# A hybrid attention and long-convolution encoder layer: scores as three fp16 products, and attention groups combined two tiles at a time

## The chip, the core and the metric

One core of a Trainium2 chip runs one program. The metric is device microseconds (us) of one execution. Engines are named as in the profile: PE is TensorE's matmul side and PEld its weight load, DVE is VectorE, ACT is ScalarE, POOL is GpSimd, SP is SyncE, which here only issues DMAs.

## The reference, cut to what matters

The layer takes a prompt of 1024 tokens and a sample of 512 tokens, width 1024, with the same weights. Of its parts only the attention matters here: 3 groups (window and dilation 128/1, 512/4, 2048/16) of 8 heads with 64 channels. Each group gives, for each token and head, an output and the logarithm of its softmax denominator, and the three groups are weighted with a softmax over these logarithms.

```python
logits = jnp.einsum('brnqhd,brnkhd->brnhqk', qb, kb) * (hd ** -0.5) + bias
logits = jnp.where(valid[:, None], logits, NEG_INF)
m = jnp.max(logits, axis=-1, keepdims=True)
p = jnp.exp(logits - m)
den = jnp.sum(p, axis=-1)
o = jnp.einsum('brnhqk,brnkhd->brnqhd', p, vb) / den
lse = m[..., 0] + jnp.log(den)
...
wts = jax.nn.softmax(jnp.stack(lses), axis=0)
attn = jnp.einsum('gbsh,gbshd->bshd', wts, jnp.stack(outs))
```

Inputs, weights and outputs are fp32.

## The kernel before, in words

Everything is in one block with one instruction stream per engine, written out by hand, and semaphores between them. The large projections are computed as three fp16 products: a factor is split into a high and a low fp16 part, and high x high, high x low and low x high are summed in PSUM (`split_product`). The scores of the attention are the exception: their factors q and k are fp32, and so are the tables of the long convolution.

**Stages.** Projection of the convolution's input (to about 500 us), attention (about 500 to 1320 us), long convolution (to about 1820 us), then the gates, the branches and the output projection (to the end).

**Attention stage.** There are 6 half groups H (4 heads each). Each has 12 tiles of q and k (`NQK`, 128 channels x 512 tokens) and 6 or 7 tiles of v. A tile is 24 matmuls, in 8 parts of 3 (`project`, L1386); tiles alternate between PSUM banks 0 and 1. ScalarE's `evacuate` (L1732) copies each finished tile to SBUF with its scale; for q and k that is an fp32 write into `qt` or `kt`. A half group is 24 steps N (12 query tiles, 2 steps each, a step is 2 heads), 144 steps in all. The tiles of the next half group are projected between the steps of the present one: `PARTS` (L521) lists the parts of each step, 6 or 7 in most of them, 4 in the last two of a half group, 2 or 3 in the last half group, none in its last 6 steps. `MIX` (L520) lists which tile ends in which step: in each of the first five half groups 12 of the 24 steps end a q or k tile. In the last half group only v tiles are left.

The order on each engine in step N, which is what sets the waits:

- PE: if N is odd, `score_pair` (L1407) for steps N+1 and N+2, 4 fp32 matmuls of 64 channels (2 channel blocks x 2 heads, the heads on rows 0 to 63 and 64 to 127); `turn(N)` (L1426), transposes of the probabilities; `value(N-1)` (L1438); the parts of step N.
- ACT: `copy(N)` (L1767) of the transposes; `evacuate` for the tile of `MIX[N-1]`; `prob(N+1)` (L1755), two Exp with their sums; every second step `result`; then fp16 copies for the filter pieces (L1793).
- DVE: `scored(N+1)` (L2139): bias added (L2155) and maximum (L2161); then `look_ahead` (L2164) for the tile of `MIX[N-1]`; then `pieces` (L2193), work for the later convolution that is spread over these steps.
- POOL: all-reduces of the weights' maxima, `load_bias`, and the DMA of each finished result.

The weight blocks (1024 x 256) are split during these steps. Tables `SCALE`, `LOW` and `LARGEST` (L881) tie this to tiles, about three of each per half group: at a `LARGEST` tile DVE takes a block's maximum (`w_max`, L828), at a `SCALE` tile DVE finds the power of two (`w_power`, L851 to L865) and ACT rounds the block to its high part (`w_hi`, L847) *ahead of* its evacuation, at a `LOW` tile DVE computes the low part (`w_low`, L872). In half groups 0 and 1 the `SCALE` tiles end in steps 4, 18 and 21; in 2 and 3 in steps 5, 16 and 21; in 4 in steps 5 and 16. All are q or k tiles. A tile with both `LOW` and `LARGEST` ends in step 19 (half groups 0 and 1) or 18 (2 and 3). The key width of a score is 256, but 128 in the sample part of the middle group and in the whole last group.

**Combination of the groups.** After the convolution, for each of 12 tiles of 128 tokens (loop at L2429): DVE takes the smallest negated maximum over the groups and the differences (L2437 to L2441), ACT takes Exp (`combine`, L1890), DVE works out the weights (L2443 to L2451) and the weighted sum of the three outputs (L2457, L2464, L2457, L2468), and for the tile before it the product with the gate (`gate`, L2390). PE transposes each result (`T` in `MSEQ`, L1608), between gate projections of 24 matmuls, one behind each transpose and six ahead of the first. POOL loads the groups' outputs (`load_og`, L1214) into two buffers, each load behind the end of the tile two before it. Between tiles DVE also splits weight blocks (behind tiles 2 and 5) and takes maxima and low parts of the gated result (behind tiles 4, 5, 6, 8, 9 and 10).

Of the kernel before, what the change touches and what calls it, by code (L numbers as in the profile page):

```python
# [26 lines left out]
P = 128  # L27
# [6 lines left out]
HD = 64  # L34
# [229 lines left out]
def build(nc, ins, cst, y_p, y_s):  # L264
# [9 lines left out]
    with ExitStack() as ctx:  # L274
# [81 lines left out]
        qt, kt, bwt = [], [], []  # L356
# [13 lines left out]
        stat = [cols[:, 2 * HH * i:2 * HH * i + 2 * HH] for i in range(6)]  # L370
        relb = small[:, 4 * NT:4 * NT + 3 * HEADS]
# [55 lines left out]
        def hg16(a, n):  # L427
# [4 lines left out]
        ogt = [mem[:, MERGED + i * 6 * OW:MERGED + (i + 1) * 6 * OW].rearrange("p (g a c) -> p g a c", g=3, a=2) for i in range(2)]  # L432
        GSC = MERGED + 12 * OW
        wts = [mem[:, GSC + 64 * i:GSC + 64 * i + 64] for i in range(2)]
        cmb = [mem[:, GSC + 128 + 2 * AW * i:GSC + 128 + 2 * AW * (i + 1)].rearrange("p (a c) -> p a c", a=2) for i in range(2)]
# [16 lines left out]
            a_score a_biased a_max a_prob a_pT a_ptcopied a_ov a_oevac f_gen f_gen_used f_ge f_up f_pq f_maxed f_alled ld_bound ld_ke ld_ko ld_ftab16  # L452
# [70 lines left out]
        def unit(N):  # L523

            H, n = N // STEPS, N % STEPS
            return H, H // 2, n // 2, n % 2

# [567 lines left out]
        def _(pool):  # L1095
# [59 lines left out]
            for b in range(2):  # L1155
                for c in (0, COL_P + SP, COL_S + SS):
                    pool.memset(kt[b][:, :, c:c + PADC], 0.0).then_inc(S["pads_ok"], 1)
# [56 lines left out]
            def load_og(t):  # L1214
                pool.dma_start(ogt[t % 2], og_d[:, P * t:P * t + P, :, :].rearrange("g p a c -> p g a c")).then_inc(ld_og[t % 2], 16)

            for i in range(NI):
# [10 lines left out]
                if o == 1:  # L1228
                    pool.wait_ge(S["f_post"], 2 * (i + 1))
                    if i + 1 == NI:  # L1230
                        for sl in range(3):
                            pool.wait_ge(ot_out[sl], 16 * ot_count(6 * NT - 1))
                        load_og(0)
                        load_og(1)
# [10 lines left out]
            for t in range(2, NT):  # L1245
                pool.wait_ge(S["g_cmb"], t - 1)
# [36 lines left out]
        def _(pe):  # L1283
# [102 lines left out]
            def project(H, m, u):  # L1386
# [20 lines left out]
            def score_pair(n):  # L1407
# [3 lines left out]
                if N % STEPS == 0:  # L1411
                    pe.wait_ge(S["a_evac"], SEQ[H, NQK - 1] + 1)
# [54 lines left out]
            pe.wait_ge(S["a_evac"], len(TILES))  # L1467
            pe.wait_ge(S["a_ptcopied"], NSTEP)
# [128 lines left out]
            for n, (kind, x, s) in enumerate(MSEQ):  # L1597
# [9 lines left out]
                for j in range(4):  # L1607
                    mm = pe.transpose(ps[:, n % 8, P * j:P * j + P], cmb[x % 2][:, 0, P * j:P * j + P], ident)  # L1608
# [31 lines left out]
        def _(act):  # L1640
# [91 lines left out]
            def evacuate(H, m):  # L1732
# [5 lines left out]
                if kind == 2:  # L1738
                    dst = vring[:, 2 * v_slot(H, i):2 * v_slot(H, i) + 2, :]
                    src = src.rearrange("p (a c) -> p a c", a=2)  # L1740
                else:
                    j, s = i // NSP, i % NSP
                    seq = 0 if s < 2 else 1
                    r = stride(g, seq)
                    if g == 0 and kind == 1:
                        dst = kt[H % 2][:, j, SPANS[s]:SPANS[s] + BANK]
                    else:

                        i0 = BANK * s // r if seq == 0 else 0
                        buf = (qt, kt)[kind][H % 2][:, j, TOK0[seq]:TOK0[seq] + LENS[seq]]  # L1750
                        dst = buf.rearrange("p (r i) -> p r i", r=r)[:, :, i0:i0 + BANK // r]
                        src = src.rearrange("p (i r) -> p r i", r=r)
                act.activation(dst, src, ACT.Copy, scale=descale[b]).then_inc(S["a_evac"], 1)
# [136 lines left out]
            def combine(t):  # L1890
                act.wait_ge(S["g_sc"], 2 * t + 1)
                act.activation(wts[t % 2][:, 8:32], wts[t % 2][:, 8:32], ACT.Exp).then_inc(S["g_exp"], 1)  # L1892
# [17 lines left out]
            for n, (kind, x, s) in enumerate(MSEQ):  # L1910
                if n in (3, 5):
                    combine(n // 2 - 1)
                if kind == "T":
# [7 lines left out]
                    if x + 2 < NT:  # L1921
                        combine(x + 2)
# [54 lines left out]
        def _(dve):  # L1977
# [161 lines left out]
            def scored(N):  # L2139
# [6 lines left out]
                if N % STEPS == 0:  # L2146
                    dve.wait_ge(ld_bias[H % 2], 16 * (H // 2 + 1 if H < 4 else 4))
                dve.wait_ge(S["a_score"], N + 1)
# [6 lines left out]
                dve.tensor_tensor(l[:, :, c0:c1], ps[:, 2 + N % 2, :].rearrange("p (x c) -> p x c", x=2)[:, :, c0:c1], bias,  # L2155
                                  ALU.add).then_inc(S["a_biased"], 1)
# [6 lines left out]

            def look_ahead(H, m):  # L2164
                prepare(H, m, lambda b: w_power(dve, chain, settle, b), lambda b: w_low(dve, b), lambda b: w_max(dve, b))
# [36 lines left out]

            for slot, tile in enumerate(FILL[0]):
# [433 lines left out]
```

## Time and profile before

| what | value |
|---|---|
| median of 3 runs | 2629.17 us (2629.15 to 2629.83) |
| the profiled execution's own time | 2635.06 us |
| its span, first to last instruction | 2633.3 us |
| PE busy | 2522.2 us (96% of the span) |
| DVE busy | 1616.7 us (61%) |
| ACT busy | 938.1 us (36%) |
| POOL busy | 478.6 us (18%) |
| mean granted clock of TensorE | 0.984 |

Busy time of PE is to be read with care, since matmuls overlap and their ends are modelled: the start of one group and the start of the next say more than durations. In a timeline a group of equal instructions has its first start, the time to its last end, and their number; in brackets stands how long the engine was idle ahead of it, and for whom.

### The profile page before, as it was taken

To read this page: it belongs to the slowest core of one execution; us is meant where nothing else is said; L and a number is where in the kernel's file an instruction comes from. 1 tells how busy PE (TensorE), PEld (TensorE's weight loads), DVE (VectorE), ACT (ScalarE), POOL (GpSimd) and SP (SyncE) were. 2 spreads that over 40 slices of the span, in tenths; PEclk is the share of its full clock that TensorE was granted. 3 is DMA by queue.
4 is the path that set the end of the run, shared out by engine and by line. 5 is a ranking of instruction groups with operands and counts; after the bars stand their busy time and mean duration, and the time that the engine had idled before them with its cause. 6 is when DMAs were issued, how large, how long until landed. Compare 5 with 4: busy or idle time off the path is not lost. (4 is left out here: it accounts for less than half of the span.)

```text
span 2633.3 us, 36120 instructions
## 1 busy us (share of the span) xinstructions
PE 2522.2 (96%) x14232; PEld 1541.7 (59%) x14232; DVE 1616.7 (61%) x2315; ACT 938.1 (36%) x1823; POOL 478.6 (18%) x462
## 2 busy tenths in 40 slices
PE   7999998999999999999799999999879999999997
PEld 4444343356666767676688888655434444444586
DVE  5747656636565656565679999767873235533543
ACT  5322222235555555555643433322531113211232
POOL 0105554400000000010035354332100000000000
PEclk9999999999999999999899999999889999999999
DMA  5824545423333424243753434445431120110132
GB/s 195 303 96 157 204 152 176 180 96 109 127 131 117 145 102 169 104 166 120 255 207 117 176 129 146 159 160 188 157 106 60 34 80 29 36 33 32 57 97 80
DMA packets 145263, 341.26 MB, mean 130 GB/s; under 512 B 8137, under 2 KB 102581, under 8 KB 138056
## 3 DMA queue, kind: packets, MB, share of 16 engines
q1 hardware_dynamic: 126312, 238.94, 26.6%
q0 software_dynamic: 18640, 93.72, 9.3%
q10 hardware_dynamic: 144, 6.29, 0.7%
q8 instruction: 114, 1.87, 0.3%
q14 instruction: 53, 0.43, 0.1%
HBM read 215.10 MB, written 130.12 MB: 131 GB/s over the span
## 5 line engine op out<-in xcount | busy, mean ns | idle before, releaser
L1288 PE MATMUL ps<-mem 128*128 128x512 f16 (+1 forms) x9312 | 1750.2, 348 | 24.0 <-ACT mem L1671 5.8
L1288 PEld LDWEIGHTS ps<-mem 128*128 128x128 f16 x9312 | 928.1, 102 | 815.4 <-issue 83.2
L847 ACT ACTIVATE mem<-mem 128x2048 f16<-128x2048 f32 (+1 forms) x56 | 108.6, 1940 | 390.3 <-DVE mem L865 390.2
L2155 DVE TENSOR_TENSOR mem<-ps,mem 128x512 f32<-128x512 f32 (+2 forms) x144 | 79.8, 554 | 235.1 <-PE ps L1421 234.4
L872 DVE SCALAR_TENSOR_TENSOR mem<-mem 128x2048 f16<-128x2048 f32 (+1 forms) x56 | 132.7, 2369 | 80.1 <-ACT mem L847 80.1
L1772 ACT ACTIVATE mem<-ps 128x512 f32<-128x512 f32 (+1 forms) x144 | 72.1, 500 | 307.6 <-PE ps L1434 307.2
L835 POOL PARTITION_ALL_REDUCE mem<-mem x56 | 45.1, 807 | 750.9 <-DVE mem L828 725.1
L1540 PE MATMUL ps<-mem 128*128 128x256 f32 x768 | 171.4, 380 | 0.6
L1475 PE MATMUL ps<-mem 128*128 128x256 f32 (+1 forms) x640 | 168.7, 422 | 0.0
L1540 PEld LDWEIGHTS ps<-mem 128*128 128x128 f32 x768 | 144.5, 190 | 24.2 <-issue 5.5
L2190 DVE TENSOR_TENSOR mem<-mem 128x1024 f16<-128x1024 f32 x96 | 117.1, 1220 | 48.3 <-ACT mem L1793 47.8
L1475 PEld LDWEIGHTS ps<-mem 128*128 128x128 f32 x640 | 120.4, 190 | 41.9 <-issue 28.7
L1188 POOL DMA_DIRECT2D s_og<-mem x72 | 39.4, 547 | 571.3 <-ACT mem L1782 556.9
L1871 ACT ACTIVATE mem<-ps 128x512 f32<-128x512 f32 x96 | 57.0, 597 | 233.0 <-PE ps L1540 233.0
L1484 PE MATMUL ps<-mem 128*128 128x256 f16 (+1 forms) x1032 | 139.3, 295 | 0.0
L1764 ACT ACTIVATE mem<-mem 128x256 f32<-128x256 f32 (+1 forms) x288 | 129.5, 455 | 10.5 <-DVE mem L2161 10.2
L2255 DVE TENSOR_TENSOR mem<-ps,mem 128x1024 f32<-128x1024 f32 x112 | 129.4, 1212 | 6.2 <-ACT mem L1852 5.5
L1948 ACT ACTIVATE mem<-ps,mem 128x512 f32<-128x512 f32 x69 | 46.1, 683 | 238.9 <-PE ps L1288 238.9
L2086 DVE SCALAR_TENSOR_TENSOR mem<-ps,mem 128x512 f32<-128x512 f32 x96 | 67.7, 742 | 99.4 <-PE ps L1372 67.9
L828 DVE TENSOR_REDUCE mem<-mem 128x1 f32<-128x2048 f32 (+1 forms) x56 | 123.3, 2203 | 7.8 <-DMA mem<-in_w_in 7.8
L1484 PEld LDWEIGHTS ps<-mem 128*128 128x128 f16 x1032 | 101.3, 98 | 36.3
L1449 PE MATMUL ps<-mem 128*128 128x64 f32 x896 | 117.6, 269 | 0.0
(190 smaller groups left out, 2604.0 us busy)
## 6 DMA issues: line engine op xcount, KB each, us to landing
s_ks<-mem SPq DMA_DIRECT2D x96, 512.0 KB, 2.7
mem<-s_ks SPq DMA_DIRECT2D x23, 2048.0 KB, 9.0
mem<-in_w_in SPq DMA_DIRECT2D x44, 1024.0 KB, 6.3
s_sums<-mem POOLq DMA_DIRECT2D x24, 1024.0 KB, 4.3
mem<-s_sums SPq DMA_DIRECT2D x48, 512.0 KB, 3.9
s_uc<-mem POOLq DMA_DIRECT2D x24, 768.5 KB, 6.1
mem<-s_uc SPq DMA_DIRECT2D x18, 1024.0 KB, 7.3
s_og<-mem POOLq DMA_DIRECT2D x72, 132.0 KB, 2.6
```

The source lines that it names most:

```text
L828: dve.tensor_reduce(amax[b % 3], raw_of(b).rearrange("p k c -> p (k c)"), AX.X, ALU.max, apply_absolute_value=True).then_inc(S["w_amax"], 1)
L847: act.activation(w_place(b)[:, 0, 0:chunks(b)], raw_of(b), ACT.Copy, scale=wscale[b % 3]).then_inc(S["w_hi"], 1)
L872: dve.scalar_tensor_tensor(w[:, 1], raw_of(b), wscale[b % 3], w[:, 0], ALU.mult, ALU.subtract).then_inc(S["w_lo"], 1)
L1288: mm = pe.matmul(out, lhs(a, k), rhs(b, k), start=(k == 0 and x == 0), stop=(k == kc - 1 and x == 2))
L1449: mm = pe.matmul(ps[:, 6 + t % 2, c], pt[N % 2][:, x, P * b:P * b + P], vring[:, 2 * v_slot(H, vi // 2) + vi % 2, c], start=(b == 0), stop ...
L1475: mm = pe.matmul(out, ftab[:, P * n:P * n + P], a[:, comp, :], start=(x == 0), stop=(x == len(terms) - 1))
L1484: mm = pe.matmul(out, ftab16[:, a, n, :], slab[:, xs, z, b, j, :], start=(y == 0 and v == 0), stop=(y == len(terms) - 1 and v == 2))
L1540: mm = pe.matmul(ps[:, fbank(u), FQ * lane + oc:FQ * lane + oc + w], yf[:, 2 * p + b, FQ * im + c:FQ * im + c + P], itab[:, INVW * half + ...
L1764: act.activation(pr[N % 2][:, x, 0:kw], lg[N % 2][:, x, 0:kw], ACT.Exp, bias=o[:, c:c + 1], accum_out=o[:, c + HH:c + HH + 1]).then_inc(S[ ...
L2155: dve.tensor_tensor(l[:, :, c0:c1], ps[:, 2 + N % 2, :].rearrange("p (x c) -> p x c", x=2)[:, :, c0:c1], bias, ALU.add).then_inc(S["a_bias ...
L2190: dve.tensor_tensor(piece_part(p, z, 1), px_half(p, 1 - z), piece_part(p, z, 0), ALU.subtract).then_inc(S["p_lo"], 1)
L2255: op = dve.tensor_tensor(o.rearrange("p k a c -> p (k a) c"), z.unsqueeze(1).to_broadcast([P, 4, FQ]), k.rearrange("p k a c -> p (k a) c") ...
```

## The change

1. `qt` and `kt` become fp16, with a high and a low part. ACT's evacuation of a q or k tile writes the raw sum times 2^-20 as the high part. A new DVE instruction (`tile_low`) reads the same PSUM bank once more and writes the low part. PE's next use of the bank, and its first score of a half group, now wait for DVE's part.
2. A score is three fp16 products instead of one fp32 product: 12 matmuls for a pair of steps instead of 4 fp32 ones. The descaling moves to `scored`, whose addition becomes a multiply and add with a scale for each partition, worked out once per half group.
3. DVE's order in a step: `tile_split` (the power of two of a weight block, then the low part of the tile) now stands ahead of `scored(N+1)`; the rest of `look_ahead` stays behind it.
4. The combination of the groups: four buffers instead of two; the small operations (minimum, differences, Exp, weights) are done once for two tiles, with the differences and the final products in three instructions (one for each group) instead of one. ACT's Exp for tiles 2k and 2k+1 stands where that of the even tile stood, the first at the same place as before. POOL loads four tiles at first and each further one behind the end of the tile four before it.

```diff
-            qt.append(grid(2, T, EARLY if i == 0 else None))
-            kt.append(grid(2, HC))
+            qt.append(halves(part(2 * T, EARLY if i == 0 else None), 2, T))
+            kt_words.append(part(2 * HC))
+            kt.append(halves(kt_words[i], 2, HC))
...
+        SHRINK = 2.0 ** -20
+        score_scale = [wsc[:, 98 + i:99 + i] for i in range(2)]
...
             def load_og(t):
-                pool.dma_start(ogt[t % 2], og_d[:, P * t:P * t + P, :, :].rearrange("g p a c -> p g a c")).then_inc(ld_og[t % 2], 16)
+                pool.dma_start(ogt[:, t % 4], og_d[:, P * t:P * t + P, :, :].rearrange("g p a c -> p g a c")).then_inc(ld_og[t // 2 % 2], 16)
...
-            for t in range(2, NT):
-                pool.wait_ge(S["g_cmb"], t - 1)
+            for t in range(4, NT):
+                pool.wait_ge(S["g_cmb"], t - 3)
                 load_og(t)
                 if t in (4, 7):
                     w_allmax(pool, M0 + 3 + (t - 4) // 3)
...
                 if n >= 2 and u == 0:
                     pe.wait_ge(S["a_evac"], n - 1)
+                    pe.wait_ge(S["a_low"], lows_until(*TILES[n - 2]))
...
                 if N % STEPS == 0:
-                    pe.wait_ge(S["a_evac"], SEQ[H, NQK - 1] + 1)
+                    pe.wait_ge(S["a_low"], lows_until(H, NQK - 1))
...
                 for x in range(2):
-                    for h in range(2):
-                        r = slice(HD * h, HD * h + HD)
-                        mm = pe.matmul(ps[:, 2 + h, 2 * P * x:2 * P * x + kw], qt[H % 2][r, x, P * t:P * t + P],
-                                       kt[H % 2][r, x, k0:k0 + kw], start=True, stop=True)
-                        if x == 1:
-                            mm.then_inc(S["a_score"], 1)
+                    for y, (a, b) in enumerate(((0, 0), (0, 1), (1, 0))):
+                        for h in range(2):
+                            r = slice(HD * h, HD * h + HD)
+                            mm = pe.matmul(ps[:, 2 + h, 2 * P * x:2 * P * x + kw], qt[H % 2][r, a, x, P * t:P * t + P],
+                                           kt[H % 2][r, b, x, k0:k0 + kw], start=(y == 0), stop=(y == 2))
+                            if x == 1 and y == 2:
+                                mm.then_inc(S["a_score"], 1)
...
+                    act.activation(dst, src, ACT.Copy, scale=descale[b]).then_inc(S["a_evac"], 1)
                 else:
...
-                act.activation(dst, src, ACT.Copy, scale=descale[b]).then_inc(S["a_evac"], 1)
+                    dst, seen = tile_place(H, m)
+                    act.activation(dst[:, 0], seen(src), ACT.Copy, scale=SHRINK).then_inc(S["a_evac"], 1)
...
-                if n in (3, 5):
-                    combine(n // 2 - 1)
+                if n == 3:
+                    combine(0)
...
-                    if x + 2 < NT:
-                        combine(x + 2)
+                    if x % 2 == 0 and x + 2 < NT:
+                        combine(x // 2 + 1)
...
-                dve.tensor_tensor(l[:, :, c0:c1], ps[:, 2 + N % 2, :].rearrange("p (x c) -> p x c", x=2)[:, :, c0:c1], bias,
-                                  ALU.add).then_inc(S["a_biased"], 1)
+                dve.scalar_tensor_tensor(l[:, :, c0:c1], ps[:, 2 + N % 2, :].rearrange("p (x c) -> p x c", x=2)[:, :, c0:c1],
+                                         score_scale[H % 2], bias, ALU.mult, ALU.add).then_inc(S["a_biased"], 1)
...
+            def tile_low(H, m):
+
+                if m < NQK:
+                    n = SEQ[H, m]
+                    dst, seen = tile_place(H, m)
+                    dve.wait_ge(S["a_evac"], n + 1)
+                    dve.scalar_tensor_tensor(dst[:, 1], seen(ps[:, n % 2, :]), SHRINK, dst[:, 0], ALU.mult, ALU.subtract
+                                             ).then_inc(S["a_low"], 1)
+
...
+            def tile_split(H, m):
+                prepare(H, m, scale=lambda b: w_power(dve, chain, settle, b))
+                tile_low(H, m)
+
             for slot, tile in enumerate(FILL[0]):
+                tile_split(*tile)
                 look_ahead(*tile)
                 pieces(slot)
             scored(0)
             for N in range(NSTEP):
+                if N >= 1:
+                    for H, m in MIX[N - 1]:
+                        tile_split(H, m)
                 if N + 1 < NSTEP:
                     scored(N + 1)
```

In the combination:

```diff
-                dve.wait_ge(ld_og[t % 2], 16 * (t // 2 + 1))
...
-                dve.tensor_tensor(e, low.unsqueeze(1).to_broadcast([P, 3, 2, HH]), nm, ALU.subtract).then_inc(S["g_sc"], 1)
-                dve.wait_ge(S["g_exp"], t + 1)
...
+                if t % 2 == 0:
...
+                    dve.wait_ge(ld_og[t // 2 % 2], 32 * (t // 4 + 1))
...
+                    for g in range(3):
+                        op = dve.tensor_tensor(both[:, :, g], low, nm[:, :, g], ALU.subtract)
+                        if g < 2:
+                            chain(op)
+                    op.then_inc(S["g_sc"], 1)
+                    dve.wait_ge(S["g_exp"], t // 2 + 1)
...
+                    for g in range(3):
+                        op = dve.tensor_tensor(both[:, :, g], both[:, :, g], total, ALU.mult)
+                        if g < 2:
+                            chain(op)
+                    op.then_inc(S["g_sc"], 1)
+                    settle()
+                    dve.wait_ge(S["g_sc"], t + 2)
+                if t >= 4:
+                    m_wait(dve, POS["T", t - 4, 0])
```

## Rows read from the trace of the kernel before

**Rows 1.** Busy time by stretch, attention: PE, PEld, DVE, ACT, POOL, clock, DMA.
```profile
640.00:680.00 40.00, 40.00 (x284) 28.12 (x283) 21.13 (x32) 19.26 (x52) 1.62 (x3) 1.00 0.25 90
```
**Rows 2.** Timeline of PE, one score pair of each key width.
```profile
651.22 1.14 PE L1421 MATMUL ps<-mem 64*128 64x256 f32 x8
652.28 0.66 PE L1434 MATMUL ps<-mem 128*128 128x128 f32 x4
...
1158.45 0.38 PE L1434 MATMUL ps<-mem 128*128 128x128 f32 x2
...
1161.86 2.16 PE L1288 MATMUL ps<-mem 128*128 128x256 f16 x18 [0.69 <-ACT mem L1753]
1163.95 0.71 PE L1421 MATMUL ps<-mem 64*128 64x128 f32 x8
1164.59 0.44 PE L1434 MATMUL ps<-mem 128*128 128x128 f32 x2
```
**Rows 3.** Groups by line: count, then busy us and mean ns, idle.
```profile
L1484 PEld LDWEIGHTS ps<-mem 128*128 128x128 f16 x1032 | 101.3, 98 | 36.3
...
L1998 DVE SCALAR_TENSOR_TENSOR mem<-ps,mem 128x512 f16<-128x512 f32 x24 | 16.6, 745 | 5.1 <-ACT mem L1662 5.0
```
**Rows 4.** Timeline of PE, steps 19 to 23 of half group 0.
```profile
688.92 0.66 PE L1434 MATMUL ps<-mem 128*128 128x128 f32 x4
...
693.75 1.46 PE L1288 MATMUL ps<-mem 128*128 128x512 f16 x6 [0.74 <-ACT mem L1753]
695.04 0.60 PE L1434 MATMUL ps<-mem 128*128 128x128 f32 x4
...
702.01 0.66 PE L1434 MATMUL ps<-mem 128*128 128x128 f32 x4
...
707.87 0.60 PE L1434 MATMUL ps<-mem 128*128 128x128 f32 x4
...
712.93 0.66 PE L1434 MATMUL ps<-mem 128*128 128x128 f32 x4
```
**Rows 5.** Timeline of ACT, step 19 of half group 0.
```profile
689.61 0.60 ACT L1772 ACTIVATE mem<-ps 128x512 f32<-128x512 f32 x1 [3.93 <-PE ps L1434]
691.02 2.00 ACT L847 ACTIVATE mem<-mem 128x2048 f16<-128x2048 f32 x1 [0.82 <-DVE mem L865]
692.93 0.67 ACT L1753 ACTIVATE mem<-ps,mem 128x512 f32<-128x512 f32 x1
693.50 0.50 ACT L1764 ACTIVATE mem<-mem 128x256 f32<-128x256 f32 x1
...
694.39 0.19 ACT L1764 ACTIVATION_READ_ACCUMULATOR mem<-mem 128x1 f32 x1
```
**Rows 6.** Timeline of DVE, steps 19 and 20 of half group 0.
```profile
689.02 0.69 DVE L2155 TENSOR_TENSOR mem<-ps,mem 128x512 f32<-128x512 f32 x1 [5.67 <-PE ps L1421]
689.75 0.69 DVE L2161 TENSOR_REDUCE mem<-mem 128x2 f32<-128x512 f32 x1
...
693.48 2.34 DVE L872 SCALAR_TENSOR_TENSOR mem<-mem 128x2048 f16<-128x2048 f32 x1
695.74 2.28 DVE L828 TENSOR_REDUCE mem<-mem 128x1 f32<-128x2048 f32 x1
```
**Rows 7.** Timeline of DVE, combination, tiles 1 and 2.
```profile
1853.12 0.18 DVE L2441 TENSOR_TENSOR mem<-mem 128x24 f32<-128x24 f32 x1
1856.21 0.18 DVE L2443 TENSOR_TENSOR mem<-mem 128x24 f32<-128x24 f32 x1 [2.91 <-ACT mem L1892]
...
1861.27 0.16 DVE L2437 TENSOR_TENSOR mem<-mem 128x8 f32<-128x8 f32 x1
...
1863.21 1.29 DVE L2457 TENSOR_TENSOR mem<-mem 128x512 f32<-128x512 f32 x2
```
**Rows 8.** Timeline of PE, combination: the first transpose.
```profile
1858.93 0.60 PE L1608 MATMUL ps<-mem 128*128 128x128 f32 x4
```
**Rows 9.** DMA issues in the combination: count, KB each, median us to landing.
```profile
mem<-s_og POOLq DMA_DIRECT2D x12, 792.0 KB, 5.0
```

More of the change, by code:

```diff
@@ L431, in build @@
         gated = hg_tile(KD * len(SPANS) - 1)
[L432 to L435, printed above, removed]
+        ogt = mem[:, MERGED:MERGED + 4 * 6 * OW].rearrange("p (t g a c) -> p t g a c", t=4, g=3, a=2)
+        GSC = MERGED + 4 * 6 * OW
+        wts = [mem[:, GSC + 128 * i:GSC + 128 * i + 128] for i in range(2)]
+        cmb = [mem[:, GSC + 256 + 2 * AW * i:GSC + 256 + 2 * AW * (i + 1)].rearrange("p (a c) -> p a c", a=2) for i in range(4)]
+        assert GSC + 256 + 8 * AW <= OUT
         m16 = halves(mem[:, BASE:BASE + KD * T], KD, T)
@@ L526, in unit, with lows_until, tile_place @@
             return H, H // 2, n // 2, n % 2
+        def lows_until(H, m):
+            return sum(x < NQK for _, x in TILES[:SEQ[H, m] + 1])
+        def tile_place(H, m):
+            kind, i, b = ptile(H, m)
+            g, j, s = H // 2, i // NSP, i % NSP
+            seq = 0 if s < 2 else 1
+            r = stride(g, seq)
+            if g == 0 and kind == 1:
+                return kt[H % 2][:, :, j, SPANS[s]:SPANS[s] + BANK], lambda src: src
+            i0 = BANK * s // r if seq == 0 else 0
+            buf = (qt, kt)[kind][H % 2][:, :, j, TOK0[seq]:TOK0[seq] + LENS[seq]]
+            return buf.rearrange("p a (r i) -> p a r i", r=r)[:, :, :, i0:i0 + BANK // r], lambda src: src.rearrange("p (i r) -> p r i", r=r)
         def ptile(H, m):
@@ L1232, in _ @@
                             pool.wait_ge(ot_out[sl], 16 * ot_count(6 * NT - 1))
-                        load_og(0)
-                        load_og(1)
+                        for t in range(4):
+                            load_og(t)
                     c, nch = chans(i)
@@ L1467, in _ @@
             pe.wait_ge(S["a_evac"], len(TILES))
+            pe.wait_ge(S["a_low"], 6 * NQK)
             pe.wait_ge(S["a_ptcopied"], NSTEP)
@@ L1888, in _, with combine @@
                         filter_copy(i + 1, x)
-            def combine(t):
-                act.wait_ge(S["g_sc"], 2 * t + 1)
-                act.activation(wts[t % 2][:, 8:32], wts[t % 2][:, 8:32], ACT.Exp).then_inc(S["g_exp"], 1)
+            def combine(k):
+                act.wait_ge(S["g_sc"], 2 * k + 1)
+                act.activation(wts[k % 2][:, 16:64], wts[k % 2][:, 16:64], ACT.Exp).then_inc(S["g_exp"], 1)
             def span_hi(s):
@@ L2147, in scored @@
                     dve.wait_ge(ld_bias[H % 2], 16 * (H // 2 + 1 if H < 4 else 4))
+                    chain(dve.tensor_scalar(score_scale[H % 2], descale[NB_U + 3 * H + 1], SHRINK ** -2, descale[NB_U + 3 * H], ALU.mult, ALU.mult))
+                    settle()
                 dve.wait_ge(S["a_score"], N + 1)
@@ L2448, in _ @@
[L2448 to L2454 removed]
+                o, w = ogt[:, t % 4], wts[t // 2 % 2]
+                acc, tmp = cmb[t % 4][:, 0, :], cmb[t % 4][:, 1, :]
+                both = w[:, 16:64].rearrange("p (t g a h) -> p t g a h", t=2, g=3, a=2)
@@ new lines, in _ @@
+                e = both[:, t % 2]
+                if t % 2 == 0:
+                    two = ogt[:, t % 4:t % 4 + 2]
+                    nm, den = two[:, :, :, :, HW:HW + HH], two[:, :, :, :, HW + HH:OW]
+                    low, total = (w[:, c:c + 16].rearrange("p (t a h) -> p t a h", t=2, a=2) for c in (0, 112))
+                    ed = w[:, 64:112].rearrange("p (t g a h) -> p t g a h", t=2, g=3, a=2)
+                    dve.wait_ge(ld_og[t // 2 % 2], 32 * (t // 4 + 1))
+                    chain(dve.tensor_tensor(low, nm[:, :, 0], nm[:, :, 1], ALU.min))
+                    settle()
+                    chain(dve.tensor_tensor(low, low, nm[:, :, 2], ALU.min))
+                    settle()
+                    for g in range(3):
[4 more added lines that the diff above has]
+                    dve.wait_ge(S["g_exp"], t // 2 + 1)
+                    chain(dve.tensor_tensor(ed.rearrange("p t g a h -> p (t g) a h"), both.rearrange("p t g a h -> p (t g) a h"),
+                                            den.rearrange("p t g a h -> p (t g) a h"), ALU.mult))
+                    settle()
+                    chain(dve.tensor_tensor(total, ed[:, :, 0], ed[:, :, 1], ALU.add))
+                    settle()
+                    chain(dve.tensor_tensor(total, total, ed[:, :, 2], ALU.add))
+                    settle()
+                    chain(dve.reciprocal(total, total))
+                    settle()
+                    for g in range(3):
[3 more added lines that the diff above has]
+                    op.then_inc(S["g_sc"], 1)
+                    settle()
+                    dve.wait_ge(S["g_sc"], t + 2)
```

41 lines of the change are left out of this document (5 added, 36 removed).

## The prediction

> **What bounds the kernel now.** I read the busy times by stretch first: in the attention stage PE is busy all of 40 us, DVE 21 and ACT 19 [rows 1]. So PE sets the pace there, and what counts is what PE executes plus each moment in which it waits. Then the timeline of PE: in the longest steps it has small gaps already, such as 0.74 us behind ACT's evacuation [rows 4]. Over the stage these gaps are about 4 us. Then the timelines of ACT and DVE in the same step [rows 5, 6], because the change lengthens the chain between them. In the combination of the groups it is the other way round: DVE is the engine without gaps, and PE waits for it [rows 7, 8].
>
> **Part 1, PE's score matmuls.** A pair of steps costs 652.28 - 651.22 = 1.06 us at key width 256 and 1164.59 - 1163.95 = 0.64 us at width 128 [rows 2]. So 128 columns in each of 8 fp32 passes cost 0.42 us, and 0.22 us is fixed. There are 40 pairs of width 256 and 32 of width 128; the 12 pairs of the last half group stand among waits for Exp and count for nothing, as PE is not the limit there; if it were, 12 x 0.15 = 1.8 us more. 20 short pairs are left. The new pair has 12 fp16 passes. A pass of the same width should need half an fp32 one: by streaming alone 12 x 0.026 = 0.32 us for 128 columns, so 0.86 and 0.54 us. This is one end: 40 x 0.20 + 20 x 0.10 = 10 us gained. The other end is that the loads set the pace: an fp16 load takes 98 ns [rows 3], 12 x 0.098 + 0.22 = 1.40 us for either width, 40 x 0.34 + 20 x 0.76 = 29 us lost. The fp32 loads of these lines must already go on beside the other head's matmuls, since 8 of them fit into 0.64 us, 0.08 us each with the fixed part in it. That row is the nearest (the same rows of the array, the same loads, only the type differs), so I take 0.96 and 0.79 us: 40 x 0.10 gained, 20 x 0.15 lost, net **-1 us**.
>
> A row shows an fp16 load of 98 ns [rows 3], alone beside a matmul of the whole array. The Trainium skill (TensorE: Matmul & The Clock Gate, section LDWEIGHTS) says that a load costs its columns divided by 1.2 per ns however few rows it has, 107 ns here, and that page's part on packing small matmuls lets it overlap only with matmuls on other rows. By that rule without overlap the term would be 40 x 0.44 + 20 x 0.86 = +35 us, with overlap near mine.
>
> **Part 2, the new link in a step.** Until now `scored(N+1)` needed only PE's scores, and DVE did it early. ACT's order is copy, evacuation, Exp; now DVE's low part stands between evacuation and `scored`, and `scored` ahead of Exp. So in a step that follows a q or k tile, the next transposes wait for a chain in a row: copy, evacuation, low part, bias, maximum, two Exp. From the start of a turn: the copy starts at +0.69 (689.61 - 688.92) [rows 4, 5] and gives way after some 0.49; evacuation 0.67 [rows 5], so 1.85; low part 0.65 on the queue (745 ns for this form [rows 3], of which the last tenth overlaps the next), 2.5; bias 0.78 (0.73 between starts [rows 6], plus 0.05 for the heavier form), maximum 0.69, so 4.0; Exp to its last sum 1.08 (693.50 to 694.58) [rows 5], and the turn at about **5.2 us**. What covers it is the distance to the next turn, 5.86 with 7 parts (707.87 - 702.01) and, with the 0.74 us gap taken off, 695.04 - 688.92 - 0.74 = 5.38 or a little less with 6. So an ordinary tile costs nothing, with about 0.1 us to spare.
>
> In a `SCALE` step ACT also rounds a weight block between copy and evacuation: 692.93 - 691.02 = 1.91 us [rows 5]. Its power of two is now found earlier, so the 0.82 us for which ACT waited goes, and the chain is 5.2 + 1.9 = **7.1 us**. By half group:
>
> - H 0, step 4: distance 5.86, stall 1.25.
> - H 0, steps 18 to 23, worked through: turn 20 comes 7.1 after turn 19 instead of 6.12, +1.0. The tile of step 19 carries low part and maximum of a block, 2.26 + 2.25 us [rows 6], and up to 2.6 us of pieces. DVE reaches the next tile's low part 2.2 us after its evacuation; turn 22 slips by 1.5. In step 21 the block for H+1 is rounded again; only 4 parts and a score pair stand in the way, 712.93 - 707.87 = 5.06 [rows 4], against 7.1: +2.1. Together 4.6.
> - H 1 the same: 5.9 for each, 11.8 for both.
> - H 2 and 3: step 5 has a score pair in its distance, and loses what the low part adds to the gap in front of the next projection, 0.6 (such a gap of 0.69 stands in rows 2). Steps 16, 18 and 21, at width 128: chain 5.9, distances 4.6 and 4.0, as both lose about 1.2 us: 1.2, 1.9 (block work, then a q or k tile) and 1.7. Together 5.4 each, 10.8.
> - H 4: 0.7 and 1.2, 0.2 for the rest: 2.1.
>
> Sum **+24.7 us**. The parts on which it rests are structural, but each distance may be off by 0.5 us: 14 rounded blocks give 15 to 35 us. Lower still only if the chain isn't one; higher if DVE falls behind for longer.
>
> **What else DVE and the queues do.** 72 low parts of 0.65 us are 47 us of DVE in some 700 us, at a share of 53% before [rows 1]: hidden, but with less room for the block work. `score_scale` is one small instruction per half group. The first turns of the stage and all steps of H 5 keep their order. POOL's all-reduce is ordered as before; SP's weight loads follow the low parts, which slip with the steps and have a spare block. In the opening run of 13 tiles PE takes over 5 us per tile, against 1.4 for evacuation and low part: nothing, unless block work falls on them, then 1 us.
>
> **Part 3, the combination.** The small operations of a tile take 1863.21 - 1861.27 = 1.94 us [rows 7]. For two tiles together they take 1.94 plus four instructions more; with 0 and 0.16 us each as bounds I take 0.1 [rows 7]. Five products and sums of 0.65 (3.4 with waits) and the gate product, 0.6, stay [rows 7]. Tiles 0 and 1: the wait of 2.91 us for Exp goes [rows 7], but DVE then comes to the gate product of tile 0 at 1853.1 + 3.4 = 1856.5, and that waits for PE's first transpose, 1858.93 + 0.60 [rows 8], behind the six gate tiles. Exp for tiles 2 and 3 waits for the sixth, too. So tile 2's products start near 1862.7, 0.5 us earlier. Tile 3 saves 1.94. Tile 4 now needs the loads of tiles 4 and 5, and the load of 5 stands on POOL behind the all-reduce that DVE's maximum behind tile 2 sets off: 5.0 us of landing [rows 9] and about 0.8 ahead of it against 4.0 of tile 3's work: 1.8 lost (0 to 3). Four more pairs save 1.54 each, 6.2. Sum: 0.5 + 1.9 - 1.8 + 6.2 = **-6.8 us**, between -3 (PE's gates become the limit at the end) and -9.5 (no load is late).
>
> **Sum.** 24.7 - 1 - 6.8 = +16.9 on the profiled execution's 2635.06, 2652 us. The median stands 5.9 us below that execution, so **2646 us**. A measurement of this kernel tells about 0.2%, 5.3 us, from no change.
>
> **Rivals.**
>
> - *The chain is covered (faster).* DVE's power of two comes earlier, so ACT starts rounding blocks earlier, and the spare time of one step absorbs the next. If 14 rounded blocks cost 0.4 us each and the 4 us of old gaps go, the stage loses 2; matmuls at the streaming end gain 10; with the combination -15 us, 2614. For it: PE waits only 4 us in the whole stage now. Against it: every link lies in a row by program order. Chance 0.20.
> - *Half of each (no change).* Stalls of 12, matmuls -4, combination -7: +1, 2630. Chance 0.12.
> - *Weight loads don't overlap (slower still).* The high end of part 1, +29: PE's cost alone decides from 1.06 us per long pair on. The distances grow with it and cover some 10 us of stalls: +29 + 15 - 7 = +37, 2666. Against it stands the 0.08 us per fp32 load. Chance 0.10.
> - *DVE becomes the bound.* Each block's work in a step with a q or k tile then costs its whole 2.3 us, not only the double ones: 20 times 1.5 more, +47, 2676. It decides from where DVE's work in two steps passes 11 us. Against: 53% busy. Chance 0.08.
>
> **How the numbers follow.** The forecast has 0.50. Its own range is 2634 to 2662: stalls 15 to 35, combination -3 to -9.5. Left out are the far half of the covered case and a part of the last one, which gives 2619 to 2670. Faster by over 0.2%: the covered case and a little of the second, 0.22. Same: 0.14, from the second and the forecast's low end. Slower: 0.64.
>
> **What would show it.** L1421's successor: 12 starts in 0.8 to 1.0 us. PE idle ahead of the transposes, for Exp, in 14 groups of 1 to 2 us, the most in steps 20 to 23 of each half group, and DVE idle for ACT's evacuation ahead of the low part. In the combination 6 small stretches of 2.3 us, and a wait for a load at tile 4. I'm wrong if PE stays at 40 of 40 us through the stage with its end no later than before, or if score pairs cost 1.4 us.

## The result, and the profile after

| | before | after |
|---|---|---|
| median of 5 runs each, side by side | 2629.83 us (2629.15 to 2643.86) | 2656.49 us (2648.28 to 2659.94) |
| ratio of the times, 95% interval | | 1.0061 [1.0041, 1.0081] |
| the profiled execution's own time | 2635.06 us | 2656.49 us |
| PE, DVE, ACT busy | 2522.2, 1616.7, 938.1 us | 2515.4, 1661.3, 922.2 us |
| mean granted clock | 0.984 | 0.981 |

The change makes the kernel slower by 0.6%, about 16 us. The medians alone lie 26.7 us apart because the runs of the kernel before spread over 15 us; the ratio weighs that. PE is busy for 7 us less, and yet the end comes later: it waits more.

**Where the time went.** In the profiled executions the first score starts 3.5 us later (567.15 and 570.63), the first turn another 1.0. From the first turn to the turn that opens the last half group it is 676.25 us before and 694.75 after, **+18.5**. The last half group takes 70.5 and 76.0. From the first gate matmul to the first matmul behind the last wait of the combination it is 141.28 and 134.73 (1856.44 to 1991.17), **-6.6**. That adds up to +21.9, and the two profiled executions lie 21.4 us apart. The start and the last half group differ as much without the change: kernels whose work is the same until then have their first score between 561.6 and 573.5 us, and what sets that was not settled. The 1.0 us at the first turn comes with the change: DVE, held up by a weight block's low part, is still at the pieces when the first scores arrive, where it was idle before. The kernels with the new scores all show it (5.0 to 5.1 us from first score to first turn, 4.1 in the others).

The +18.5 is one execution's figure. Two of the kernels below have the same attention code as the kernel after, and the same stretch took 699.35 us (`scores_alone`) and 699.16 us (`og_load_ahead`) in them, so the loss is 18.5 to 23.1 us. The three differ in the clock behind a few stalls (last section): four steps of each differ from the kernel after, and all others agree within 0.03 us.

The busy times by stretch, columns as in [rows 1]. The first stretch is the one of before; the second holds steps 19 to 23 of half group 0.

```profile
640.00:680.00 40.00, 40.00 (x315) 28.29 (x313) 22.63 (x34) 19.32 (x50) 1.62 (x3) 1.00 0.26 95
690.00:730.00 40.00, 34.07 (x258) 23.36 (x255) 27.99 (x40) 21.05 (x47) 3.65 (x5) 1.00 0.37 130
```

In ordinary steps PE is still busy all the time. In the late steps of a half group it is idle for 6 of 40 us, at full clock, with DVE 70% busy: so neither engine's own work is the limit. The timeline of PE there, to be laid beside [rows 4]:

```profile
691.03 0.83 PE L1443 MATMUL ps<-mem 64*128 64x256 f16 x12
691.79 0.66 PE L1456 MATMUL ps<-mem 128*128 128x128 f32 x4
...
696.39 1.46 PE L1308 MATMUL ps<-mem 128*128 128x512 f16 x6 [0.52 <-DVE mem L2186]
...
698.81 0.66 PE L1456 MATMUL ps<-mem 128*128 128x128 f32 x4 [0.96 <-ACT mem L1778]
...
705.53 0.65 PE L1456 MATMUL ps<-mem 128*128 128x128 f32 x4
...
713.34 0.66 PE L1456 MATMUL ps<-mem 128*128 128x128 f32 x4 [1.79 <-ACT mem L1778]
...
719.19 0.83 PE L1443 MATMUL ps<-mem 64*128 64x256 f16 x12 [1.73 <-DVE mem L2171]
...
720.95 0.66 PE L1456 MATMUL ps<-mem 128*128 128x128 f32 x4 [0.93 <-ACT mem L1778]
...
724.90 0.60 PE L1456 MATMUL ps<-mem 128*128 128x128 f32 x4
```

L1456 opens a turn. From turn 19 (691.79) to 20, 21, 22, 23 and 24 the distances are 7.02, 6.72, 7.81, 7.61 and 3.95 us, where they were 6.12, 6.97, 5.86, 5.06 and 3.95. Turn 21, for which nothing was late, shows the gain of the new matmuls, 0.25 us. And a pair of scores takes 691.79 - 691.03 = **0.76 us** from start to start, not the 1.06 of [rows 2]; at key width 128 it is 0.44 (1299.75 to 1300.19) and not 0.64.

Then who holds the turn. The timeline of ACT in the step of turn 19, beside [rows 5]:

```profile
692.48 0.60 ACT L1786 ACTIVATE mem<-ps 128x512 f32<-128x512 f32 x1 [3.63 <-PE ps L1456]
692.97 1.99 ACT L867 ACTIVATE mem<-mem 128x2048 f16<-128x2048 f32 x1
694.86 0.59 ACT L1767 ACTIVATE mem<-ps 128x512 f16<-128x512 f32 x1
697.66 0.51 ACT L1778 ACTIVATE mem<-mem 128x256 f32<-128x256 f32 x1 [2.21 <-DVE mem L2177]
```

and of DVE, beside [rows 6]:

```profile
695.55 0.69 DVE L2186 SCALAR_TENSOR_TENSOR mem<-ps,mem 128x512 f16<-128x512 f32 x1 [8.35 <-ACT mem L1767]
696.16 0.74 DVE L2171 SCALAR_TENSOR_TENSOR mem<-ps,mem 128x512 f32<-128x512 f32 x1
696.94 0.69 DVE L2177 TENSOR_REDUCE mem<-mem 128x2 f32<-128x512 f32 x1
...
703.05 2.34 DVE L892 SCALAR_TENSOR_TENSOR mem<-mem 128x2048 f16<-128x2048 f32 x1
...
705.31 2.28 DVE L848 TENSOR_REDUCE mem<-mem 128x1 f32<-128x2048 f32 x1
...
709.96 0.68 DVE L2186 SCALAR_TENSOR_TENSOR mem<-ps,mem 128x512 f16<-128x512 f32 x1
```

Read them as one chain: turn 691.79, copy 692.48, block rounded 692.97, tile evacuated 694.86 (ready 695.45), low part 695.55, bias 696.16, maximum 696.94, Exp 697.66, next turn 698.81. The scores for the bias had lain in PSUM since 691.9, and DVE was idle for 8.35 us ahead of the low part. The last row is the second form of the loss: the tile evacuated at 706.71 gets its low part at 709.96, as DVE is still at the block's low part, maximum and pieces, and the bias stands behind that.

The waits in the first five half groups (us in total, times, longest), after:

```profile
ACT mem L1778 <- DVE mem L2177: 145.1, 89, 4.9
...
PE ps L1456 <- ACT mem L1778: 15.6, 17, 1.8
PE ps L1308 <- DVE mem L2186: 10.6, 8, 2.7
PE ps L1443 <- DVE mem L2171: 4.4, 4, 1.7
```

and before:

```profile
ACT mem L1764 <- DVE mem L2161: 4.9, 17, 0.7
PE ps L1288 <- ACT mem L1753: 3.1, 5, 0.7
PE ps L1434 <- ACT mem L1764: 0.8, 3, 0.3
```

ACT's Exp waits for DVE's maximum 145 us instead of 5: what was done ahead of time is now just in time, and late wherever a step holds extra work. PE is idle for 30.6 us instead of 3.9: 15.6 for Exp and 4.4 for the addition of the bias, which are the chain above, and 10.6 for the low part of a tile, because the PSUM bank of that tile is not free before.

DVE in the combination, beside [rows 7]:

```profile
1877.29 0.17 DVE L2474 TENSOR_TENSOR mem<-mem 128x16 f32<-128x16 f32 x1 [1.26 <-DMA mem<-s_og]
...
1888.63 0.69 DVE L2423 TENSOR_TENSOR mem<-ps,mem 128x512 f32<-128x512 f32 x1 [2.02 <-ACT mem L1942]
1889.24 0.17 DVE L2474 TENSOR_TENSOR mem<-mem 128x16 f32<-128x16 f32 x1
...
1891.70 1.29 DVE L2504 TENSOR_TENSOR mem<-mem 128x512 f32<-128x512 f32 x2
...
1908.05 0.18 DVE L2474 TENSOR_TENSOR mem<-mem 128x16 f32<-128x16 f32 x1 [2.11 <-DMA mem<-s_og]
...
1956.74 0.21 DVE L2484 TENSOR_TENSOR mem<-mem 128x48 f32<-128x48 f32 x1 [1.69 <-ACT mem L1906]
```

The small operations of two tiles take 1891.70 - 1889.24 = 2.46 us. There are waits for the groups' outputs ahead of tiles 0, 4 and 10 (1.17 us there), and for the gate of tile 0.

### The profile page after: what moved, and what is told of

It reads as the page before. It is cut to its first block and busy times, and to the rows that moved or that the text cites. A ratio compares the mean times of both kernels' runs of the same rounds, so it can differ in the third digit from the quotient of the medians.

```text
span 2654.7 us, 36740 instructions
## 1 busy us (share of the span) xinstructions
PE 2515.4 (95%) x14520; PEld 1532.3 (58%) x14520; DVE 1661.3 (63%) x2369; ACT 922.2 (35%) x1805; POOL 477.0 (18%) x462
## 5 line engine op out<-in xcount | busy, mean ns | idle before, releaser
L1308 PE MATMUL ps<-mem 128*128 128x512 f16 (+1 forms) x9312 | 1756.2, 349 | 28.7 <-DVE mem L2186 10.6
L2186 DVE SCALAR_TENSOR_TENSOR mem<-ps,mem 128x512 f16<-128x512 f32 x72 | 49.8, 691 | 253.7 <-ACT mem L1767 253.6
```

Of the source, the lines that this page charges most:

```text
L1308: mm = pe.matmul(out, lhs(a, k), rhs(b, k), start=(k == 0 and x == 0), stop=(k == kc - 1 and x == 2))
```

## The experiments

Theory: two terms of opposite sign, cheaper matmuls and a chain in a row in which the low part stands ahead of the scores. Rivals: DVE is simply too busy, or the loss belongs to the three fp16 products themselves. The "stage" below is the time from the first turn to the turn that opens the last half group, 676.25 us before and 694.75 after. The kernel before had a median of 2636.5 us beside these runs, and ratios are to it.

**1. The halves of the change.** `combination_alone` is the kernel before with item 4 of the change and nothing else; `scores_alone` is the kernel after with the old combination.

> The kernel before with the combination in pairs and its four buffers only. Theory: from the first gate matmul to the matmuls behind the last low part it takes 6 to 7 us less than the 141.3 us of before, and the kernel 6 to 7 us less, 2623. Rival (what DVE saves is given back further on, since PE's long run behind it is the limit): under 2 us of gain in the total.

> The changed kernel with the combination of before. Theory: the attention part carries the whole loss: 18 to 25 us above before, 2648 to 2655 and 6 to 7 us above the changed kernel. Rival (part of the loss comes from the new memory layout or the loads of the combination): less than 15 us above before.

`combination_alone`: ratio 0.9971 [0.9958, 0.9983], median 2629.19 against 2636.5 us; stage 676.45 us, as before. `scores_alone`: 1.0088 [1.0072, 1.0104], 2659.9 us; stage 699.35. The product of the two ratios is 1.0059, the change itself has 1.0061. The halves are independent, and the loss is all in the scores. `combination_alone` gained 7.6 us by its ratio, where 6 to 7 were expected; its stretch of the combination took 136.96 us, only 4.3 below before, of which 2.9 are there by the transpose of tile 10. The last half group takes 70.64 us in `scores_alone`: the 5.5 us above are no part of the change.

**2. DVE's order.** `low_behind_scores` keeps everything of the change but puts DVE's order back:

```diff
                 if N + 1 < NSTEP:
                     scored(N + 1)
+                if N >= 1:
+                    for H, m in MIX[N - 1]:
+                        tile_split(H, m)
+                        look_ahead(H, m)
...
-                        tile_split(H, m)
```

`power_first_low_behind` does the same with the low part alone; the power of two of a weight block, which ACT waits for, stays ahead of the scores.

> The changed kernel, but in each step DVE does scored(N+1) first and then the power of two, the tile's low part and the block work. All instructions stay, only DVE's order. Theory (the stalls come from the row evacuation, low part, bias, maximum, Exp): the first five half groups, which took 18.5 us more than before from the first transposes to step 23 of the fifth, fall below before by the gain of the score matmuls, some 12 to 16 us, since the pair costs 0.76 and 0.44 us instead of 1.06 and 0.64; the whole kernel comes 15 to 22 us below before, about 2610. Rival (DVE is the limit by the sum of its work, or PE's wait for the bank's low part): the same work and the same waits on the bank stay, so the time stays within 6 us of the changed kernel, about 2650.

> As the one with the low parts behind the scores, but the power of two of a weight block stays ahead of scored. Theory: the gaps of 0.7 us in the steps with a rounded block (ACT waits 0.8 us for the power of two) go, so 2 to 5 us less than with the power of two behind. Rival (that wait is covered by PE's work): no difference above 1 us.

`low_behind_scores`: ratio 0.9944 [0.9928, 0.9961], 2622.09 us, by the two ratios some 31 us below the kernel after; stage 671.91, 22.8 below it and 4.3 below before. The order on DVE is the cause of most of the loss, and fp16 scores in the right place are a gain. But the stage was expected to gain 12 to 16 us on before, and the kernel 15 to 22, where the ratio gives 14.8. What is left shows in DVE's and ACT's rows of half group 0:

```profile
704.12 2.00 ACT L867 ACTIVATE mem<-mem 128x2048 f16<-128x2048 f32 x1 [1.11 <-DVE mem L885]
706.03 0.58 ACT L1767 ACTIVATE mem<-ps 128x512 f16<-128x512 f32 x1
...
706.71 0.69 DVE L2186 SCALAR_TENSOR_TENSOR mem<-ps,mem 128x512 f16<-128x512 f32 x1 [2.62 <-ACT mem L1767]
...
707.46 0.83 PE L1443 MATMUL ps<-mem 64*128 64x256 f16 x12 [1.69 <-DVE mem L2186]
```

ACT waits for the power of two, rounds, and evacuates only then, and PE's next score or tile waits for the low part of that tile. So the low part has two customers: the scores behind it on DVE, and the bank that PE wants back. `power_first_low_behind` takes the wait for the power of two away: 0.9934 [0.9918, 0.9950], 2619.91 us, stage 665.45, 6.5 less where 2 to 5 were expected. The times of the two can't be told apart, as the last half group, where they do nearly the same, took 71.17 and 74.37 us. The stages can, since the difference lies in the steps with a rounded block and comes again from one half group to the next: step 19 takes 5.83 us instead of 6.88 in half group 0 and instead of 6.89 in half group 1.

**3. ACT's rounding of a block.** In the kernel after, ACT rounds a block ahead of the evacuation. `rounding_behind_evacuation` swaps the two, with DVE's order left as the change has it:

```diff
             def evacuate(H, m):
-                prepare(H, m, scale=lambda b: w_hi(act, b))
...
+                prepare(H, m, scale=lambda b: w_hi(act, b))
```

`rounding_behind_exp` puts it one place further, behind the two Exp of the step.

> The changed kernel, DVE's order unchanged (low part ahead of scored), but ACT rounds a weight block behind the tile's evacuation instead of ahead of it, in all steps. Theory (in the 14 steps with a rounded block 1.9 us of rounding stand in the row in front of the low part): DVE's low part, bias and maximum then run beside the rounding, so 10 to 20 of the 18.5 us lost in the first five half groups come back; what stays are the steps in which DVE is late behind block work. Rival (the low part alone makes the stalls, wherever the rounding stands): under 4 us come back.

> As before it, but the rounding stands behind the Exp of the next step. Theory: another 0 to 3 us, since Exp no longer waits for a rounding that ends after the maximum; first five half groups 675 to 682 us against 694.8. Rival as above, and a second one: DVE's low part of the block then waits for a rounding that comes too late, and the time rises.

`rounding_behind_evacuation`: 0.9969 [0.9957, 0.9980], 2628.31 us; stage 673.62, which gives back 21.1 us, slightly more than the 10 to 20 expected. So some three fifths of the 34.5 us of stalls (18.5 and the 16.0 that the cheaper matmuls gain) hung on the 14 rounded blocks, and not on how busy DVE was. ACT's and DVE's rows at such a step:

```profile
683.36 0.59 ACT L1766 ACTIVATE mem<-ps 128x512 f16<-128x512 f32 x1
...
683.84 2.00 ACT L867 ACTIVATE mem<-mem 128x2048 f16<-128x2048 f32 x1
684.05 0.69 DVE L2186 SCALAR_TENSOR_TENSOR mem<-ps,mem 128x512 f16<-128x512 f32 x1 [6.46 <-ACT mem L1766]
...
686.16 0.51 ACT L1778 ACTIVATE mem<-mem 128x256 f32<-128x256 f32 x1 [0.32 <-DVE mem L2177]
```

The 2.0 us of rounding lie in the gap in which ACT would wait for DVE's three instructions anyhow, 2.21 us in the kernel after.

`rounding_behind_exp` missed: another 0 to 3 us less was expected, and the stage is 7.6 us longer, 681.24; ratio 0.9994 [0.9979, 1.0008]. Its timeline of step 20:

```profile
687.54 1.99 ACT L867 ACTIVATE mem<-mem 128x2048 f16<-128x2048 f32 x1
...
687.77 0.60 PE L1456 MATMUL ps<-mem 128*128 128x128 f32 x4
...
689.80 1.04 ACT L1808 ACTIVATE mem<-mem 128x1024 f16<-128x1024 f32 x1
...
690.75 0.58 ACT L1787 ACTIVATE mem<-ps 128x512 f32<-128x512 f32 x1
...
695.09 0.66 PE L1456 MATMUL ps<-mem 128*128 128x128 f32 x4 [0.58 <-ACT mem L1779]
```

The turn is done at 688.4, but ACT comes to its copy only at 690.75, behind the rounding and the pieces. With the low part ahead of the scores everything hangs on that copy, and the step takes 7.32 us where it took 6.66 with the rounding behind the evacuation; the two after it, with DVE's block work begun 1.9 us later behind the turn (693.83 - 687.77 against 691.55 - 687.39), 9.03 and 6.47 instead of 7.80 and 5.71. So it was neither a rounding that the next low part of a block waited for, nor DVE alone: the gap that hides the rounding lies between evacuation and Exp, and behind Exp there is none.

**4. The load of tile 5.** `og_load_ahead` is the kernel after with the load of the groups' outputs for tile 5 ahead of the all-reduce on POOL:

```diff
-                if t in (4, 7):
-                    w_allmax(pool, M0 + 3 + (t - 4) // 3)
+                if t in (5, 7):
+                    w_allmax(pool, M0 + 3 + (t - 5) // 2)
```

> The changed kernel, but on POOL the load of tile 5 of the groups' outputs stands ahead of the all-reduce of a weight block. Theory: DVE's wait of 2.1 us for that load at tile 4 of the combination goes, and the stretch from the first gate matmul to the last wait, 134.7 us, is 1.5 to 2 us shorter. Rival (Exp or PE's gate tiles take its place there): under 0.5 us.

Ratio 1.0054 [1.0035, 1.0072], 2654.75 us: not to be told from the kernel after by time. In the trace the wait of 2.11 us at tile 4 is gone, and PE's transpose of tile 10 starts 103.08 us behind the first gate matmul instead of 105.30, 2.2 earlier. At the end of the stretch 1.1 are left, 133.60 against 134.73, where 1.5 to 2 were expected: the 24 matmuls behind that transpose, ahead of which PE had waited 3.72 us in both, took 7.59 us instead of 6.50, at the lower clock for longer. The 2.2 us came again in `all_together` (103.09), so the load is worth them; what the end of the stretch keeps differs from one execution to the next.

**5. All together.** `all_together` has the kernel after with the power of two ahead of the scores, the low part behind them, the rounding behind Exp, and the load of tile 5 ahead.

> Power of two ahead of scored, low parts behind it, rounding behind Exp, and the load of tile 5 ahead of the all-reduce: the candidate for the best version. Theory: attention as with the power of two first or up to 3 us less, combination 2 us less, together 2612 to 2618 where the kernel before takes 2630 to 2637. Rival (the last gaps have other causes, rounding late delays the blocks' low parts): no better than 2619.

Ratio **0.9911 [0.9894, 0.9928]**, 2612.58 us (2605.64 to 2618.96): 24 us below before and by the ratios 40 below after, the best of all. Stage 658.29, 18.2 us below before; combination 131.56, 9.7 below (3.2 below after). The profiled execution stands 29.4 us below that of before, as its first score came 3.7 us earlier too. The stretch that lost 6 us above is full. Turn 19 stands at 683.37 here, so the same steps are:

```profile
682.00:722.00 40.00, 40.00 (x310) 28.09 (x308) 34.11 (x48) 23.67 (x55) 4.19 (x6) 1.00 0.46 154
```

DVE is busy for more of these 40 us than in the kernel after (34.1 us against 28.0), and PE never waits for it. Here the rounding behind Exp pays: it is the only difference in the stage from `power_first_low_behind`, which took 665.45. The reading is that Exp no longer hangs on the copy of the same step. A rounding directly behind the evacuation was not run with this order, so which of the two places is better here is open. One loss of the low part stays: step 20 of half groups 2 and 3 takes 7.0 us, before 5.5, with 1.81 us of waiting for the low part each, and these are the only 3.6 us in which PE waits in the whole stage.

## Why the prediction was right, and where it was off

2646 us was forecast, with 2619 to 2670 as the range and slower as the likely sign. The result is slower and 10 us above. Against the profiled execution of before I had +16.9; the ratio says +16, with an interval of +11 to +21. That near hit is partly luck: two terms were off by 10 and 15 us, in opposite directions. As measured, the three terms give 34.5 - 16.0 - 6.6 = +11.9 and not +16.9; 1.0 more is the first turn, which I had named and not added, and the rest is the clock and what stayed unsettled. The forecast's own range has a slip: its terms end at 2660, not at 2662.

- **Score matmuls: mis-sized.** The term was -1 us, from 0.96 and 0.79 us per pair. These two figures have no working of their own, they only stand between the two ends; they let the loads set a part of the pace, and the loads set none of it, since the matmuls of a pair start 109 ns apart per product at width 256 and 56 ns at 128, with the same loads. Measured 0.76 and 0.44, so 40 x 0.30 + 20 x 0.20 = **-16 us**, beyond even my streaming end (0.86 and 0.54). I had kept the 0.22 us of fixed cost of the fp32 pair; going by the two widths the new pair has 0.32 us per 128 columns, as I had it, and only 0.12 fixed. Distances without a stall confirm it (the even ones from 2 to 8 in half group 0: 6.32 to 6.36 before, 6.02 to 6.11 after), and so does the stage of `all_together`.
- **Weight loads.** These fp16 loads take 95 ns each. The group of the stage, and the 12 of the pair at 691.03 together:

```profile
L1443 PEld LDWEIGHTS ps<-mem 64*128 64x128 f16 x720 | 27.2, 95 | 24.5 <-issue 16.8 <-DVE mem L2186 4.7 <-DVE mem L2171 1.3
...
691.02 0.55 PEld L1443 LDWEIGHTS ps<-mem 64*128 64x128 f16 x12 [0.42 <-issue]
```

  12 in a row would be 1.14 us, and they take 0.55 together, so they run beside one another. They also run beside the matmuls: from the second product on, both heads' next loads start 1 to 4 ns behind both heads' matmuls (691.149 and 691.152 behind 691.147 and 691.151). The Trainium skill (TensorE: Matmul & The Clock Gate, section LDWEIGHTS) gives the columns divided by 1.2, an estimate of 107 ns for such a load; the trace is a little below that. By the same page of the Trainium skill (section Part 3: Packing small matmuls) a load overlaps with matmuls in flight only where their rows differ. This trace differs: as both halves of the rows are at a matmul then, each load also lies over the matmul on its own rows. The rival that loads don't overlap is refuted.
- **The chain: right mechanism, mis-sized.** It stands where it was said to, in steps 20 to 23 most of all, and the trace shows its links in the order given. Turn 6 of half group 0: 1.16 us against 1.25; turn 20: 0.90 against 1.0; turn 22: 1.95 against 1.5; turn 23: 2.85 against 2.1 (2.55 in distance, and 0.30 by which the pair in it is cheaper). By half group, the loss in distance plus the gain of the matmuls gives 7.2, 7.3, 8.0, 8.9 and 3.1 us where I had 5.9, 5.9, 5.4, 5.4 and 2.1: **34.5 us, not 24.7**, at the upper end of 15 to 35. Most of what is missing, 6.1 of 9.8 us, lies in half groups 2 and 3. Their step 20 takes 8.34 us instead of 5.49, with the pair's gain 3.1 lost where I had 1.9. There PE waits for the low part of a tile, because the *bank* isn't free. I had priced this wait in step 5 only, at 0.6 us, and elsewhere the wait for Exp. DVE's block work holds that low part up by way of ACT, from the timelines, after:

```profile
988.84 2.28 DVE L848 TENSOR_REDUCE mem<-mem 128x1 f32<-128x2048 f32 x1
...
991.03 1.22 DVE L2215 TENSOR_TENSOR mem<-mem 128x1024 f16<-128x1024 f32 x1
...
992.29 1.06 ACT L1807 ACTIVATE mem<-mem 128x1024 f16<-128x1024 f32 x1 [4.34 <-DVE mem L2215]
...
993.51 0.59 ACT L1767 ACTIVATE mem<-ps 128x512 f16<-128x512 f32 x1
994.13 0.69 DVE L2186 SCALAR_TENSOR_TENSOR mem<-ps,mem 128x512 f16<-128x512 f32 x1 [1.88 <-ACT mem L1767]
...
994.97 0.88 PE L1308 MATMUL ps<-mem 128*128 128x512 f16 x3 [2.66 <-DVE mem L2186]
```

  ACT's fp16 copy of a filter piece waits for DVE's low part of that piece, which stands behind the block's maximum, and the evacuation stands behind the copy. In `all_together` the same row remains (ACT waits 5.22 us there), and with it the 1.81 us; no run took it apart. Not foreseen either are 0.9 us in step 20 of half group 4 and 0.3 to 0.6 in step 11 of half groups 2 to 4. Of the 34.5 us, 2.8 are the lower clock behind two such waits (below).
- **The combination.** -6.8 forecast, -6.6 in the stretch of the kernel after, -4.3 in that of `combination_alone` and -7.6 by its ratio. The small operations (2.46 us against 2.3), the gate wait of tile 0 (2.02) and the late load at tile 4 (2.11 against 1.8) came as said. But the -6.6 is not made of my terms alone: waits for DMA at tiles 0 and 10 (1.26 and 1.17) and for Exp at tile 10 (1.69) were not in it, and at the transpose of tile 10 only 3.9 us are gained (109.21 to 105.30). Another 1.35 come behind it, where 24 matmuls took 7.86 us before and 6.50 after, a matter of the clock, and 1.3 at the very end.
- **Rivals.** The covered chain is refuted for this order, and `all_together` shows that it is true for another. DVE as the bound is refuted: 28 of 40 us busy in the worst stretch, and moving ACT's work gives back 21 us with DVE's order untouched.

## What to carry to other kernels

A wait that two engines pass to and fro has a budget, the distance between two turns of the engine that sets the pace; before putting a new instruction ahead of one that was early, add up the chain in a row and compare it with that distance, for ordinary steps and for those with extra work, and put the new one behind instead if its result is wanted later. An extra piece of work costs nothing in the one gap where its engine waits anyway, and can cost again one place further, here 7.6 us over 14 blocks of 2.0; so look for the gap in the timeline, not for the lowest busy share. And where a buffer has gained a second reader, price the return of the buffer beside the result, with all that stands ahead of the new reader on every engine of its row.

## What the runs showed of the hardware that was not expected

**A stall can cost twice.** In `scores_alone` the same gaps as in the kernel after, 1.73 and 0.93 us (ahead of turn 23, at 720.82 there and at 720.95 in the kernel after), are followed by half the clock. Busy times of this stretch, and PE's timeline:

```profile
720.80:726.00 5.20, 5.18 (x25) 4.44 (x26) 4.93 (x10) 3.11 (x8) 1.31 (x2) 0.50 0.52 207
```

```profile
720.82 1.12 PE L1455 MATMUL ps<-mem 128*128 128x128 f32 x4 [0.93 <-ACT mem L1777]
...
727.72 0.60 PE L1455 MATMUL ps<-mem 128*128 128x128 f32 x4
```

At a granted clock of 0.50, 1.2 GHz, the step takes 6.90 us, where the kernel after, at 1.00 and 2.4 GHz, takes 3.95 with the same instructions. In the kernel after it happened at other places: behind the wait of 2.66 us in half group 2 step 21 takes 6.32 us instead of 5.20 (columns as above, the clock is 0.74):

```profile
995.00:1001.50 6.50, 6.46 (x36) 3.53 (x37) 6.15 (x14) 3.41 (x13) 0.12 (x1) 0.74 0.28 100
```

Which gap of 1 to 3 us brings the clock down is not the same from one execution to the next, and makes most of the spread of the stage: step 21 of half group 3, behind the same wait, took 5.20 us in the kernel after, 6.87 in `scores_alone` and 6.67 in `og_load_ahead`. It does not explain the last half group, 76.0 us in the kernel after and 70.6 in `scores_alone` at nearly the same clock, 0.87 and 0.88: PE waited 18.7 us there in the one and 15.1 in the other, and why is open.

**Small fp16 products of half the rows are cheap.** At width 128 the group behind 12 load and matmul pairs of 64 rows starts 0.44 us after them, 37 ns a pair, though one load has 95 ns. The matmuls of the two heads, on rows 0 to 63 and 64 to 127, start 3 to 4 ns apart in the trace, and the next two follow 56 ns later, 109 ns at width 256: 24 fp16 matmuls of all rows at width 256 take 109 ns each too (722.28 to 724.90 in the kernel after), so the two heads cost the time of one.
